# Hybrid attention, convolution and MoE layer: order of q tile loads, router loads and the combine steps

**Profile.** The page is one execution under the profiler, slowest core; times in us unless marked ns, Lnnn a source line. Parts: engine busy times, 40 slices in busy tenths (PEclk is TensorE's granted clock), DMA queues, the critical chain, the costliest instruction groups (busy, mean ns, idle before and its releaser), DMA issues. The chain is left out here.

```text
span 4473.7 us, 38101 instructions
## 1 busy us (share of the span) xinstructions
PE 3937.9 (88%) x12454; PEld 2008.5 (45%) x12455; DVE 1666.0 (37%) x4251; ACT 944.5 (21%) x1824; POOL 450.5 (10%) x596
## 2 busy tenths in 40 slices
PE   6999984999998887489999999769999999997887
PEld 3555572555554544134444444434444444443333
DVE  1111102555555554576677766530000000002332
ACT  1111102444444444001011101101111111111222
POOL 1111141121212211000000000000000000001110
PEclk9999955999999998699999999879999999998999
DMA  3111124000000000401101111248555476473221
GB/s 130 54 42 52 38 44 195 5 8 8 8 8 8 10 10 17 149 30 48 48 31 42 47 48 34 78 168 317 210 212 203 147 259 253 157 274 135 92 85 69
DMA packets 178890, 421.90 MB, mean 94 GB/s; under 512 B 11733, under 2 KB 40409, under 8 KB 178808
## 3 DMA queue, kind: packets, MB, share of 16 engines
q1 hardware_dynamic: 145808, 311.96, 20.1%
q10 hardware_dynamic: 20200, 62.61, 3.6%
q0 software_dynamic: 12800, 46.27, 3.0%
HBM read 332.81 MB, written 88.01 MB: 94 GB/s over the span
## 5 line engine op out<-in xcount | busy, mean ns | idle before, releaser
L1406 DVE SCALAR_TENSOR_TENSOR d_conv_acc<-d_conv_in,d_conv_tapsT,d_conv_acc 128x128 f32<-128x128 f32 x2040 | 541.0, 345 | 0.0
L465 PE MATMUL a_Z<-w_proj,a_hT 128*128 128x512 f32 (+1 forms) x1280 | 506.2, 556 | 0.7 <-ACT a_hT L342 0.7
L1309 PE MATMUL d_G<-w_merge,d_hT 128*128 128x512 f32 x1024 | 449.7, 597 | 25.9 <-ACT d_conv_biasT L1240 25.9
L1752 PE MATMUL e_Y<-w_down,e_hT 128*128 128x512 f32 x752 | 333.9, 597 | 33.9 <-issue 33.9
L465 PEld LDWEIGHTS a_Z<-w_proj,a_hT 128*128 128x128 f32 x1280 | 242.7, 191 | 253.5 <-issue 238.4
L1734 PE MATMUL e_G<-w_gate,e_xT 128*128 128x512 f32 x752 | 333.4, 596 | 0.9 <-DVE e_xT L1783 0.9
L1738 PE MATMUL e_U<-w_up,e_xT 128*128 128x512 f32 x752 | 330.4, 592 | 0.0
L1015 ACT ACTIVATE b_pT_ring<-b_X 128x512 f32<-128x512 f32 x412 | 245.9, 597 | 361.3 <-PE b_X L937 275.3
L1309 PEld LDWEIGHTS d_G<-w_merge,d_hT 128*128 128x128 f32 x1024 | 194.0, 192 | 259.1 <-issue 233.1
L952 PE MATMUL b_O<-b_pT_ring,vsel 128*65 128x512 f32 x544 | 293.6, 632 | 1.0 <-ACT b_pT_ring L1015 1.0
L1787 DVE TENSOR_TENSOR e_h_rows<-e_U,e_silu 128x512 f32<-128x512 f32 x47 | 32.5, 692 | 620.3 <-PE e_U L1738 620.3
(11 more groups left out here) (352 smaller groups left out, 4667.7 us busy)
## 6 DMA issues: line engine op xcount, KB each, us to landing
w_gate<-in_w_exp_gate SPq DMA_DIRECT2D x32, 2048.0 KB, 11.4
w_up<-in_w_exp_up SPq DMA_DIRECT2D x32, 2048.0 KB, 16.4
w_down<-in_w_exp_down SPq DMA_DIRECT2D x32, 2048.0 KB, 22.0
y_d<-e_y_rows ACTq DMA_DIRECT2D x47, 512.0 KB, 9.0
y_d<-zero_row SPq DMA_DIRECT2D x1, 16384.0 KB, 52.1
w_proj<-in_w_in SPq DMA_DIRECT2D x4, 2048.0 KB, 14.8
a_x_rows<-in_x SPq DMA_DIRECT2D x16, 512.0 KB
hT_d<-a_hT SPq DMA_DIRECT2D x16, 512.0 KB, 2.6
```

The lines of the kernel that those rows point to most:

```text
L465: last = nc.tensor.matmul(Z[n][:, 0:m], hT[:, k, :], w[:, k, o:o + m], start=(k == 0), stop=(k == KD - 1))
L1309: last = nc.tensor.matmul(G[b][:, :], hT[:, k, :], K.wm[half][:, k, ts(b, HALF)], start=(k == 0), stop=(k == KD - 1))
L1406: ins = nc.vector.scalar_tensor_tensor(acc[:, k, :], src, cwT[:, k, t:t + 1], acc[:, k, :], ALU.mult, ALU.add)
L1752: last = nc.tensor.matmul(Y[b][:, :], hT[:, k, :], wd[par][:, k, ts(b, 512)], start=(k == 0), stop=(k == KF - 1))
```

**Timings so far.**

| What | Before |
|---|---|
| time, median of 3 runs | 4472.98 us (4471.73 to 4474.85) |
| the profiled execution | 4475.32 us, span 4473.7 us |
| PE busy | 3937.9 us (88%) |
| DVE busy, ACT busy | 1666.0 us (37%), 944.5 us (21%) |
| f_G, gate matmuls of combine, L1929, x512 | 222.3 us, mean 592 ns |
| f_Q, projection of combine, L1923, x128 | 90.7 us, mean 874 ns; idle before 66.3 us, ended by DVE f_gate L1961 |
| d_G, gate matmuls of merge, L1309 | idle before 25.9 us, ended by ACT d_conv_biasT L1240 |
| y_d<-zero_row, 16384 KB | 52.1 us from issue to landing |

**Task.**

```python
def reference(x, p, ...):                       # 2048 tokens, D = 1024, one layer
    h = rmsnorm(x, attn_norm_g); z = h @ w_in   # q, k/v, gates, conv input, merge gates
    attn = nsa(q, kc, vc, ks, vs, kw, vw, gates, slopes)   # compressed + selected + window
    y_a = attn @ w_attn_out
    y_c = conformer_conv(z[..., OFF_CONV:OFF_MERGE], ...)  # GLU, causal conv 31, LayerNorm, swish
    mg = sigmoid(z[..., OFF_MERGE:] + merge_b)
    x = x + (mg[..., :D] * y_a + mg[..., D:] * y_c) @ w_out
    x = x + hier_moe(rmsnorm(x, ffn_norm_g), ...)          # top-1 group, top-2 of 8 experts
    gate = sigmoid(rmsnorm(x, ple_norm_g) @ w_ple_gate + b_ple_gate)
    x = x + gate * (p @ w_ple_proj)
```

**Modification.** The first two q tiles are loaded ahead of the merge weights and zeros, which are issued on the same queue after the third q tile. In merge, ScalarE issues the convolution's tap and bias loads first, and the router loads after it has copied the taps. In combine, TensorE transposes tile j, then does the projection of tile j-1, then the gate matmuls of tile j; ScalarE copies pT last in its step, and VectorE waits for each half of the projection ahead of the gating.

```diff
@@ -599,7 +599,7 @@
 
     with ExitStack() as ctx:
         S = Sems(nc, ctx, "s")
-        s_b, s_a, s_z = S("high"), S("done"), S("zeroed")
+        s_b, s_a = S("high"), S("done")
         block = ctx.enter_context(nc.Block())
 
         @block.scalar
@@ -610,17 +610,9 @@
             for g in range(NKV):
                 nc.scalar.copy(K.keyA[0:HD, g, :], K.keyB[0:HD, g, :].bitcast(F32))
 
-        @block.sync
-        def _(sp):
-            load_merge_weights(sp, K, 0)
-
-            sp.wait_ge(s_z, 1)
-            sp.dma_start(K.y_d[NE * P:, :].rearrange("(b p) n -> p b n", p=P),
-                         K.zero_row[:, :].unsqueeze(1).to_broadcast([P, MAX_BLK - NE, D])).then_inc(K.s_zero, 16)
-
         @block.vector
         def _(dve):
-            nc.vector.memset(K.zero_row[:, :], 0.0).then_inc(s_z, 1)
+            nc.vector.memset(K.zero_row[:, :], 0.0)
             for g in range(NKV):
                 dve.wait_ge(s_b, g + 1)
                 nc.vector.tensor_tensor(K.keyA[HD:P, g, :], K.kselT[0:HD, g, :],
@@ -800,6 +792,10 @@
                     filled(sp, ("Q", t - 2, 1))
                     sp.wait_ge(s_aug, t - 1)
                 sp.dma_start(qrow[t % 2][:, :, :].rearrange("p h n -> p (h n)"), K.q_d[tile_at(t)]).then_inc(s_q[t % 2], 16)
+                if t == 2:
+                    load_merge_weights(sp, K, 0)
+                    sp.dma_start(K.y_d[NE * P:, :].rearrange("(b p) n -> p b n", p=P),
+                                 K.zero_row[:, :].unsqueeze(1).to_broadcast([P, MAX_BLK - NE, D])).then_inc(K.s_zero, 16)
             sp.wait_ge(K.s_zero, 16)
 
         @block.gpsimd
@@ -1226,18 +1222,18 @@
 
         @block.scalar
         def _(act):
-            act.dma_start(xt[:, :], x_view[0]).then_inc(s_xl, 16)
             act.dma_start(h2[0:CW, 0:CONV], K.conv_w[0]).then_inc(s_cl, 16)
             act.dma_start(h2[0:NCH, CONV:CONV + P], K.conv_b[0].rearrange("(c p) -> c p", p=P)).then_inc(s_cl, 16)
+            act.dma_start(xt[:, :], x_view[0]).then_inc(s_xl, 16)
             act.dma_start(wa[:, :, :], K.w_attn_out[0].rearrange("(k p) n -> p k n", p=P)).then_inc(s_wa, 16)
             act.dma_start(wc[:, :, :], K.w_conv_out[0].rearrange("(k p) n -> p k n", p=P)).then_inc(s_wc, 16)
             act.dma_start(wo[:, :, :], K.w_out[0].rearrange("(k p) n -> p k n", p=P)).then_inc(s_wo, 16)
+            act.wait_ge(s_ct, 1)
+            nc.scalar.copy(cwT[:, :, :], T[0][:, :, 0:CW])
+            nc.scalar.copy(cbT[:, :], T[0][:, 0, 64:64 + NCH]).then_inc(s_cte, 1)
             act.dma_start(wr[:, :, 0:NG], K.w_router_group[0].rearrange("(k p) n -> p k n", p=P)).then_inc(s_wo, 16)
             act.dma_start(wr[:, :, NG:NL], K.w_router_expert[0].rearrange("(k p) n -> p k n", p=P))\
                 .then_inc(s_wo, 16)
-            act.wait_ge(s_ct, 1)
-            nc.scalar.copy(cwT[:, :, :], T[0][:, :, 0:CW])
-            nc.scalar.copy(cbT[:, :], T[0][:, 0, 64:64 + NCH]).then_inc(s_cte, 1)
 
             def sigmoids(j, half):
                 act.wait_ge(s_ga, 4 * j + 2 * half + 2)
@@ -1890,50 +1886,57 @@
                 if now:
                     act.wait_ge(s_x3, j + 1)
                     nc.scalar.activation(junk[:, :], x3[:, :], ACT.Square, accum_out=ssq[:, :]).then_inc(s_ssq, 1)
-                    act.wait_ge(s_t, 3 * j + 1)
-                    nc.scalar.copy(pT[:, :, :], TP[:, 0:KP, :]).then_inc(s_hT, 1)
                     for n in range(2):
                         act.wait_ge(s_t, 3 * j + n + 2)
                         nc.scalar.copy(hT[:, 4 * n:4 * n + 4, :], T[n][:, :, :]).then_inc(s_hT, 1)
                 if last:
                     act.wait_ge(s_ga, 2 * j)
                     nc.scalar.activation(gt[:, :], gt[:, :], ACT.Sigmoid).then_inc(s_gs, 1)
+                if now:
+                    if last:
+                        act.wait_ge(s_q, 2 * j)
+                    nc.scalar.copy(pT[:, :, :], TP[:, 0:KP, :]).then_inc(s_hT, 1)
             lag1(act, Chain(act, c_x[1]), step)
 
         @block.tensor
         def _(pe):
             def step(j, now, last):
-                if not now:
-                    return
-                pe.wait_ge(s_ld, 32 * j + 32)
-                for k in range(KP):
-                    lastt = nc.tensor.transpose(TP[:, k, :], p[:, ts(k, P)], K.ident[:, :])
-                lastt.then_inc(s_t, 1)
-                pe.wait_ge(s_h, j + 1)
-                for n in range(2):
-                    for k in range(4):
-                        lastt = nc.tensor.transpose(T[n][:, k, :], h3[:, ts(4 * n + k, P)], K.ident[:, :])
+                if now:
+                    pe.wait_ge(s_ld, 32 * j + 32)
+                    wait_if(pe, s_hT, 3 * j)
+                    for k in range(KP):
+                        lastt = nc.tensor.transpose(TP[:, k, :], p[:, ts(k, P)], K.ident[:, :])
                     lastt.then_inc(s_t, 1)
-                if isinstance(j, int) and j == 0:
-                    pe.wait_ge(K.s_wpl, 32)
-                pe.wait_ge(s_hT, 3 * j + 1)
-                wait_if(pe, s_gm, 2 * j)
-                for b in range(2):
-                    for k in range(KP):
-                        lastt = nc.tensor.matmul(Q[b][:, :], pT[:, k, :], wp[:, k, ts(b, 512)],
-                                                 start=(k == 0), stop=(k == KP - 1))
-                    lastt.then_inc(s_q, 1)
-                pe.wait_ge(s_hT, 3 * j + 3)
-                for b in range(2):
-                    for k in range(KD):
-                        lastt = nc.tensor.matmul(G[b][:, :], hT[:, k, :], wg[:, k, ts(b, 512)],
-                                                 start=(k == 0), stop=(k == KD - 1))
-                    lastt.then_inc(s_g, 1)
+                    pe.wait_ge(s_h, j + 1)
+                    for n in range(2):
+                        for k in range(4):
+                            lastt = nc.tensor.transpose(T[n][:, k, :], h3[:, ts(4 * n + k, P)], K.ident[:, :])
+                        lastt.then_inc(s_t, 1)
+                    if isinstance(j, int) and j == 0:
+                        pe.wait_ge(K.s_wpl, 32)
+                if last:
+                    pe.wait_ge(s_hT, 3 * j)
+                    pe.wait_ge(s_gm, 2 * j)
+                    for b in range(2):
+                        for k in range(KP):
+                            lastt = nc.tensor.matmul(Q[b][:, :], pT[:, k, :], wp[:, k, ts(b, 512)],
+                                                     start=(k == 0), stop=(k == KP - 1))
+                        lastt.then_inc(s_q, 1)
+                if now:
+                    pe.wait_ge(s_hT, 3 * j + 2)
+                    if last:
+                        pe.wait_ge(s_ga, 2 * j)
+                    for b in range(2):
+                        for k in range(KD):
+                            lastt = nc.tensor.matmul(G[b][:, :], hT[:, k, :], wg[:, k, ts(b, 512)],
+                                                     start=(k == 0), stop=(k == KD - 1))
+                        lastt.then_inc(s_g, 1)
             lag1(pe, Chain(pe, c_x[2]), step)
 
         @block.vector
         def _(dve):
             c = Chain(dve, c_dve)
+            dve.sem_inc(s_gm, 2)
             dve.wait_ge(s_c, 32)
 
             def step(j, now, last):
@@ -1958,9 +1961,10 @@
                                                 ALU.add).then_inc(s_ga, 1)
                     dve.wait_ge(s_gs, j)
                     for b in range(2):
+                        dve.wait_ge(s_q, 2 * (j - 1) + b + 1)
                         nc.vector.tensor_tensor(gt[:, ts(b, 512)], Q[b][:, :], gt[:, ts(b, 512)],
                                                 ALU.mult).then_inc(s_gm, 1)
-                    dve.wait_ge(s_gm, 2 * j)
+                    dve.wait_ge(s_gm, 2 * j + 2)
                     dve.wait_ge(s_st, 16 * j)
                     nc.vector.tensor_tensor(o[:, :], gt[:, :], keep[:, :], ALU.add).then_inc(s_o, 1)
                 if now:
```

**Outcome.** Change in run time: -3.3%.

| What | Before | After |
|---|---|---|
| time, median of 4 runs each | 4473.56 us | 4327.81 us (4325.65 to 4329.57) |
| ratio | | 0.9674 (95% interval 0.9657 to 0.9691) |
| span of the profiled execution | 4473.7 us | 4324.0 us |
| PE busy | 3937.9 us (88%) | 3907.5 us (90%) |

The kernel is 145.7 us faster by the medians, and 149.7 us by the two profiled spans.

The account below looks back on a forecast made before the run. The prediction took TensorE to be waiting for something else in three places: 43 + 12.5 + 94 = 149 us off, giving 4324; with 2 us kept back for deferred traffic it forecast 4326 us, between 4308 and 4350.

Parts of the forecast that it names:

- three terms: Gains forecast at the start of attention (43 us), the start of merge (12.5 us) and in combine (94 us).
- 2 us kept back: Whole kernel: 2 us held back from the summed gain for the deferred traffic meeting work.
- Combine, 94 us forecast: Combine: projection runs while ScalarE and VectorE work; 14 periods give 86 us, the loop's two ends about 8 more.
- the loop through sigmoid, gating, store, next load and normalised rows: Combine: one of two remaining loops, 18.9 us from 4090.90 to 4109.80, claimed to set the new period.
- TensorE's loop: Combine: the other remaining loop, transposes, projection and gate matmuls, about 18.5 us at the full granted clock.
- The loop's two ends: Combine's first and last steps: about 8 us, as there too the projection leaves the way of the gate matmuls.
- the period's term: Combine: 14 periods, each 6.1 us shorter than 25.0 us, together 86 us.
- Start of attention: First q tiles land about 3 us after issue, so TensorE starts near 694.5 instead of 737.88: 43 us.
- The way to a slower kernel: 20 MB starve attention's stores and instruction loads, combine's period stays 25 us: about 4490 us; slower had chance 0.01.
- Start of merge: Convolution sets merge's start and waits for the last constants, landing at 1810.3 against 1823.1: gain 12.5 us, not 29.

**Why the prediction was right.**

The prediction was 4326 us, with 149 us of gain in three terms and 2 us kept back; the median is 4327.8 us. The main cause of the gain is combine's new order: with each tile's projection done one step later, ahead of the next tile's gate matmuls, and nothing else changed, the kernel went from 4473.2 to 4377.9 us, 95.3 of the 145.7 us. The two profiled executions differ by 149.7 us, and the trace places it: 0.4 us ahead of attention, 41.9 in attention, 12.9 from merge's first load to the experts' first transposes, nothing (0.1 us more) in the experts, 94.6 in combine.

- **Combine, 94 us forecast.** It said that the projection waits for the previous tile's gating and holds up the gate matmuls, and that in the new order it runs while ScalarE and VectorE work. From the first h transposes to the end the stage took 402.8 us before and 308.2 us after, 94.6 less. The period fell from 25.02 to 18.73 us; 18.9 was forecast, read off as the loop through sigmoid, gating, store, next load and normalised rows. That this loop, and not TensorE's own, sets the period was shown by issuing combine's output store from ScalarE, so that the next loads don't stand behind it: the period fell on to 18.26 us, which is TensorE's loop (forecast at about 18.5).
- **The clock in it.** The forecast took TensorE's loop at the full clock, and gave no reason why it should stay there, although before the projection averaged 874 ns a matmul and the gate matmuls 592. It did stay there: 1.00 over the changed loop. What that is worth was measured on the old order. With five extra matmul statements filling its 4.42 us wait, the granted clock was 1.00 in the projection, where it had been 0.50 to 0.59 in the first 3 us of each, and the kernel took 4447.2 us instead of 4476.2. So about 29 us of the 88 that the 14 periods give (14 times 2.08) are the clock, and 59 the wait. The forecast had the whole period's gain in one figure and did not part the two.
- **The loop's two ends, 8 us forecast.** They gave 6.5. The tail gave 5.2 (from the last h transposes to the end, 32.5 us before and 27.3 after). The head (from the first to the second h transposes) gave only 1.3, since the first gate matmuls now come right behind a wait for loads and run their first microseconds at a granted clock of 0.56: 15.91 us instead of 13.90. Before, the first projection had taken that. This term came out 1.5 us short, and the period's term, 88.1 for 86, made up for it; that the two errors cancel is luck.
- **Start of attention, 43 us forecast.** TensorE's first transposes moved by 42.9 us, and merge's start by 42.3, of which 0.4 had been there before attention. The forecast had them start at 694.5, when the q tile lands. They started at 694.99: the tile was there by 693.7, and GpSimd's clearing writes, which end at 694.94, were now the last wait, so a faster load would give nothing more. With the q tiles loaded ahead and nothing else changed the kernel took 4432.3 us instead of 4473.2. For the deferred 20 MB 2 us were kept back. No cost of theirs is shown: from first transposes to merge's first load, three profiles with this traffic took 1048.3 to 1049.3 us and five without it 1044.8 to 1050.1. The way to a slower kernel, in which that traffic starves attention, left no trace.
- **Start of merge, 12.5 us forecast, and not the 29 that TensorE's wait suggests.** The convolution starts 11.8 us earlier within its stage, and the stage took 12.9 us less. The forecast said that the convolution, not TensorE, sets the start and waits for the last constants; so it does. The forecast's own times, 1823.1 and 1810.3, differ by 12.8 and not 12.5, and the constants landed 20.9 us after their issue instead of the 19.7 taken. With merge's load order changed and nothing else the kernel took 4466.5 us instead of 4476.2.
- **The sum.** The median's 145.7 us lies 1.3 below the 147 forecast. So close a hit is in part luck, as the same stage varies by more from one execution to the next: attention in the old order by 5.3 us over five profiles.

**What to carry to other kernels.**

Where an engine waits in a loop, look for work of the tile before that is ready at that moment and put it there; then work out every loop that remains, through DMA queues too, as the longest of them is the new period. A wait's printed size is a bound on neither side: TensorE's 4.4 us were worth 6.3 a step, as the clock fell with it, and its 26 us at the start of merge were worth 10 to 13, as another engine waited for something else. A load that is needed at once must not be issued behind bulk traffic or behind a store that waits.

**What the runs showed of the hardware.**

- Behind each TensorE wait of 4.42 us the granted clock was 0.50 to 0.59 in the first 3 us of the next projection; in five of 15 projections it stayed low for the next 3 us too (0.51 to 0.61), in ten it was back at 0.84 to 1.00. After the changed loop's idle time of at most 0.4 us it stayed at 1.00. Five matmul statements of useless work per step, ten matmuls in the profile, in that wait made the kernel 0.6% faster.
- 20 MB at about 420 GB/s, moved beside running attention, did not lengthen it by anything that stands out: 1048.3 to 1049.3 us in three profiles with it, 1044.8 to 1050.1 in five without.
- Two router loads of 16 and 128 KB kept the issuing engine for 13.94 and 14.88 us, at the time when the DMA engines were full of weights:

```profile
1750.54 13.94 ACTq L1234 DMA_DIRECT2D d_w_router<-in_w_router_group  x1
...
1764.51 14.88 ACTq L1235 DMA_DIRECT2D d_w_router<-in_w_router_expert  x1
```

- In the kernel before, the first q tile's issue, 264 KB behind 20 MB on the same queue, kept SyncE for 32.23 us:

```profile
691.35 32.23 SPq L802 DMA_DIRECT2D b_q_tile<-q_d  x1
```

A load's bytes don't tell how long its engine is held. What makes an issue so long, the small pieces of the router loads or the traffic ahead of them, was not tried.
